# Modulation sums as multiply and add on GpSimd, four weight rows-blocks to a chunk, reduced over partitions one round later

### Which function is being tuned?

```python
def modulation(cond, w_mod, b_mod):
    m = jax.nn.silu(cond) @ w_mod + b_mod            # [1024] @ [1024, 6144] + [6144]
    return jnp.split(m[..., None, :], N_MOD, axis=-1)

def swiglu_ffn(h, w_ffn_in, w_ffn_out):              # the first block's feed-forward stage
    gate, up = jnp.split(h @ w_ffn_in, 2, axis=-1)
    return (jax.nn.silu(gate) * up) @ w_ffn_out
```

### Which lines change?

A block of `w_mod` is now two sets of 128 rows by 512 columns. GpSimd multiplies each set by its condition column into a temporary tile and adds that to an accumulator of 128 by 512, waiting for its own instruction between the steps; four blocks make a chunk of 512 outputs. The first two of the six vectors (chunks 0 to 3) are done for both conditions, with eight GpSimd instructions a block and two accumulators; the others for one, with four. One round later TensorE multiplies the accumulator's four column tiles with a column of the constant `mean` (1/1024), and VectorE scales by 1024 and adds the bias. Four blocks (chunk 4) stand in the second half of the mix outputs, the other 44 before the `gate` block of each feed-forward round. There is one accumulator per condition, which comes free when TensorE has read it.

```diff
     def modulate(self):
         ...
+        c, kp = divmod(self.mods, KD // 2)
+        c = MOD_ORDER[c]
         self.mods += 1
         block = self.weights_take("mod")
-        b, st = self.project("mod", "mod", 2, [(block.hi[:, k, :], self.context[:, k, :]) for k in range(KD)],
-                             [block.ready, self.context_ready], dve=1, dst=self.mod[:, j, :],
-                             shift=self.v_b_mod[:, j:j + 1].to_broadcast([P, 2]))
-        self.weights_done(block, st.full)
+        pair = (0, 1) if c < 2 * KD // 4 else (0,)
+        acc = [self.acc[m][(self.mods - 1) // 4 % len(self.acc[m])] for m in pair]
+        st = self.add("mod", "mod", pool=4 * len(pair), ready=latest(block.ready, self.context_ready), first=kp == 0,
+                      acc=[x[:, :] for x in acc], before=None if kp == 0 else self.mod_last,
+                      free=latest(*[self.acc_free[x.name] for x in acc]) if kp == 0 else [],
+                      terms=[[(m, block.hi[:, k, :], self.context[:, 2 * kp + k, m:m + 1]) for m in pair] for k in range(2)], tmp=self.mod_tmp[:, :])
+        self.mod_last = st.pool_done
+        self.weights_done(block, self.mod_last)
+        if kp == KD // 2 - 1:
+            self.mod_full.append((c, pair, acc, self.mod_last))
+
+    def modulation_sums(self):
+        while self.mod_full:
+            c, pair, acc, acc_done = self.mod_full.pop(0)
+            b, bank_free = self.take()
+            y = self.bank[b][:, 0:8].rearrange("p (j m) -> p j m", m=2)
+            st = self.add("mod_sum", "modsum", dve=1, bank_free=bank_free, full=self.full(b), acc_done=acc_done,
+                          sums=[(y[:, j, m:m + 1], acc[m][:, j * P:(j + 1) * P], self.mean[:, 0:1]) for j in range(4) for m in pair],
+                          ...
+            for x in acc:
+                self.acc_free[x.name] = [st.full]
+            self.mod_ready = [st.dve_done]
...
+        self.acc = [[self.place(f"mod_acc{i}", [P, HALF])] for i in range(2)]
+        self.mod_tmp = self.place("mod_tmp", [P, HALF])
...
             for j in range(KF):
+                self.modulation_sums()
+                self.modulate()
                 gate = self.weights_take(names[0])
                 ...
-                self.modulate()
...
+        elif kind == "mod":                      # on GpSimd
+            done, n = sems["mod_pool"], st.pool
+            ...
+            for k, terms in enumerate(st.terms):
+                for m, weight, column in terms:
+                    if st.first and k == 0:
+                        pool.tensor_scalar(st.tmp, weight, column, None, ALU.mult).then_inc(done, 1)
+                        w.wait_ge("mod_pool", n + 1)
+                        pool.tensor_copy(st.acc[m], st.tmp).then_inc(done, 1)
+                    else:
+                        pool.tensor_scalar(st.tmp, weight, column, None, ALU.mult).then_inc(done, 1)
+                        w.wait_ge("mod_pool", n + 1)
+                        pool.tensor_tensor(st.acc[m], st.acc[m], st.tmp, ALU.add).then_inc(done, 1)
+                    n += 2
+                    w.wait_ge("mod_pool", n)
...
+MOD_ORDER = (4, 0, 1, 2, 3, 5, 6, 7, 8, 9, 10, 11)
...
-    mods = [("mod", mod[:, :, j * P:(j + 1) * P], KD, P, False) for j in range(6 * KD)]
-    for _ in range(2):
+    mods = [("mod", mod[:, k:k + 2, c * HALF:(c + 1) * HALF], 2, HALF, False) for c in MOD_ORDER for k in range(0, KD, 2)]
+    for half in range(2):
         for j in range(KD):
             ...
-            plan.append(mods.pop(0))
+            if half == 1 and j % 2:
+                plan.append(mods.pop(0))
...
         for j in range(KF):
-            plan += column_blocks(w_in, names[0], [j * P]) + column_blocks(w_in, names[1], [FFN + j * P])
             if between:
                 plan.append(between.pop(0))
+            plan += column_blocks(w_in, names[0], [j * P]) + column_blocks(w_in, names[1], [FFN + j * P])
```

More of the change, by code:

```diff
@@ L449, in setup @@
             self.vec[:, 3, CONV5 * 12 + n * KD:CONV5 * 12 + (n + 1) * KD] for n in range(4))
-        self.mods, self.mod_ready = 0, []
+        self.mods, self.mod_ready, self.mod_full = 0, [], []
     def setup_turns(self, rows, tap_rows):
@@ L476, in modulate @@
             return
-        j = self.mods
+        c, kp = divmod(self.mods, KD // 2)
+        c = MOD_ORDER[c]
         self.mods += 1
         block = self.weights_take("mod")
-        b, st = self.project("mod", "mod", 2, [(block.hi[:, k, :], self.context[:, k, :]) for k in range(KD)],
-                             [block.ready, self.context_ready], dve=1, dst=self.mod[:, j, :],
-                             shift=self.v_b_mod[:, j:j + 1].to_broadcast([P, 2]))
-        self.weights_done(block, st.full)
@@ L484, in modulate @@
-        self.release(b, st.dve_done)
-        self.mod_ready = [st.dve_done]
+        pair = (0, 1) if c < 2 * KD // 4 else (0,)
[4 more added lines that the diff above has]
+                      terms=[[(m, block.hi[:, k, :], self.context[:, 2 * kp + k, m:m + 1]) for m in pair] for k in range(2)], tmp=self.mod_tmp[:, :])
@@ new lines, in modulate @@
+        self.mod_last = st.pool_done
[9 more added lines that the diff above has]
+                          sums=[(y[:, j, m:m + 1], acc[m][:, j * P:(j + 1) * P], self.mean[:, 0:1]) for j in range(4) for m in pair],
+                          mean_ready=self.mean_ready, dst=self.mod[:, 4 * c:4 * c + 4, 0:len(pair)], y=y[:, :, 0:len(pair)],
+                          shift=self.v_b_mod[:, 4 * c:4 * c + 4].unsqueeze(2).to_broadcast([P, 4, len(pair)]))
+            self.release(b, st.dve_done)
+            for x in acc:
+                self.acc_free[x.name] = [st.full]
+            self.mod_ready = [st.dve_done]
@@ L487, in modulated_gain @@
     def modulated_gain(self, col, gain, index, n):
-        st = self.add("mod_gain", "mod", dve=n, ready=self.mod_ready, gain=gain,
+        st = self.add("mod_gain", "modsum", dve=n, ready=self.mod_ready, gain=gain,
                       pairs=[(col[:, m, :], self.mod[:, index * KD:(index + 1) * KD, m]) for m in range(n)])
@@ L792, in first_mix_outputs @@
         assert self.cursor == end
+        self.acc = [[self.place(f"mod_acc{i}", [P, HALF])] for i in range(2)]
+        self.mod_tmp = self.place("mod_tmp", [P, HALF])
+        self.acc_free = {x.name: latest(free) for group in self.acc for x in group}
+        self.after_mod = self.cursor
         self.add("row_load", src=broadcast(a["g_post_mix"], D), dst=gain[:, :], free=latest(free), sem="in_gain")
@@ L1643, in pool_program @@
             pool.tensor_tensor(st.m["vb"][:, :, :], st.v3, st.vb_scale, ALU.mult).then_inc(done, 1)
+        elif kind == "mod":
+            done, n = sems["mod_pool"], st.pool
+            for token in latest(st.ready, st.free):
+                w.wait_ge(*token)
+            if st.before:
+                w.wait_ge(*st.before)
+            for k, terms in enumerate(st.terms):
[10 more added lines that the diff above has]
+                    w.wait_ge("mod_pool", n)
         elif kind == "prep_first":
@@ L1693, in tensor_program @@
         elif kind in ("glu_gate", "glu_up", "gate", "v", "qk", "conv_out_mm", "attn_out_mm", "ffn_gate", "ffn_up", "ffn_side",
-                      "z", "qkv", "pool", "pool_mix", "conv_mean", "mod"):
+                      "z", "qkv", "pool", "pool_mix", "conv_mean"):
             for token in st.ready:
@@ L1699, in tensor_program @@
             product(st.y, st.terms).then_inc(sems[st.full[0]], 1)
+        elif kind == "mod_sum":
+            w.wait_ge(*st.acc_done)
+            for token in latest(st.bank_free, st.mean_ready):
+                w.wait_ge(*token)
+            for y, acc, column in st.sums:
+                done = product(y, [(acc, column)])
+            done.then_inc(sems[st.full[0]], 1)
         elif kind == "toep":
@@ L2115, in vector_program @@
             dve.tensor_tensor(st.lo, st.src4, st.hi.bitcast(F32), ALU.subtract).then_inc(done, 1)
-        elif kind == "mod":
+        elif kind == "mod_sum":
             w.wait_ge(*st.full)
-            dve.tensor_tensor(st.dst, st.y, st.shift, ALU.add).then_inc(sems["mod_dve"], 1)
+            dve.scalar_tensor_tensor(st.dst, st.y, float(D), st.shift, ALU.mult, ALU.add).then_inc(sems["modsum_dve"], 1)
         elif kind == "mod_gain":
@@ L2122, in vector_program @@
             for col, scale in st.pairs:
-                dve.scalar_tensor_tensor(col, scale, 1.0, st.gain, ALU.add, ALU.mult).then_inc(sems["mod_dve"], 1)
+                dve.scalar_tensor_tensor(col, scale, 1.0, st.gain, ALU.add, ALU.mult).then_inc(sems["modsum_dve"], 1)
         elif kind == "glu_up":
@@ L2634, in schedule @@
     x1 = p.first_mix_outputs(free)
-    free = p.begin_phase(p.after_half)
+    free = p.begin_phase(p.after_mod)
     p.add("row_load", src=broadcast(a["g_post_ffn"], D), dst=p.post[:, :], free=latest(free), sem="in_post")
@@ L2639, in then @@
     def then(half_free, stored):
```

(1 more changed line is left out.)

### What did one profiled run look like?

How to read it: one execution, slowest core, us unless ns; L and a number is a source line. 1 busy time by engine, 2 the same in 40 slices (tenths; PEclk the granted TensorE clock), 3 DMA queues, 4 the chain that set the end, 5 groups by cost and what they waited for, 6 DMA issues and landing times.

```text
span 4502.9 us, 47572 instructions
## 1 busy us (share of the span) xinstructions
PE 3906.7 (87%) x19519; PEld 3232.7 (72%) x19519; DVE 2039.4 (45%) x3405; ACT 1238.5 (28%) x1911; POOL 349.2 (8%) x404
## 2 busy tenths in 40 slices
PE   7699998998498899999995996688987679999997
PEld 5577876877277788878784775578886468877875
DVE  5555254255454432433334544444455444444542
ACT  3133233233323322322223221212211222233321
POOL 1000000000000000000000000333332000000000
PEclk9889989899799999999997996799999789999998
DMA  4411112121254444434333212100001332234332
GB/s 109 81 56 55 48 51 62 44 59 46 90 181 138 157 126 123 139 116 130 97 103 112 75 64 79 59 20 20 20 10 41 111 107 80 85 108 122 102 94 70
DMA packets 419259, 381.45 MB, mean 85 GB/s; under 512 B 15854, under 2 KB 344291, under 8 KB 419044
## 3 DMA queue, kind: packets, MB, share of 16 engines
q1 hardware_dynamic: 395732, 301.65, 22.3%
q0 software_dynamic: 23312, 76.77, 5.7%
HBM read 323.63 MB, written 54.72 MB: 84 GB/s over the span
## 4 chain that ended last, share of the span: by engine, by line
PE 53%; DVE 10%; DMA 5%; ACT 3%; issue 2%; POOL 2%; POOLq 0%; SPq 0%; DVEq 0%; ACTq 0%
PE bank L1664 31%; PE bank L1745 13%; PE bank L1669 8%; DMA x<-scratch_x 2%; POOL C L1650 1%; DVE x L2257 1%; PE bank L1675 1%; DVE acc L2319 1%; DVE wlo L2085 1%; DMA x<-in_x_dram 1%; DVE bank L2254 1%; ACT whi L1863 1%; DVE T L2432 1%; DMA conv<-scratch_conv 0%; DVE A L2412 0%
## 5 line engine op out<-in xcount | busy, mean ns | idle before, releaser
L2085 DVE TENSOR_TENSOR wlo<-raw,whi 128x1024 fp32r<-128x1024 f32 (+1 forms) x421 | 504.1, 1202 | 1026.0 <-ACT whi L1863 1025.0
L1664 PE MATMUL bank<-half_hi,whi 128*128 128x512 f32 x1664 | 666.4, 401 | 30.9 <-DVE wlo L2085 16.7
L1664 PE MATMUL bank<-half_hi,wlo 128*128 128x512 f32 x1664 | 662.2, 398 | 0.0
L1664 PE MATMUL bank<-half_lo,whi 128*128 128x512 f32 x1664 | 661.3, 397 | 0.0
L1863 ACT ACTIVATE whi<-raw 128x1024 fp32r<-128x1024 f32 (+1 forms) x421 | 433.4, 1035 | 597.9 <-PE bank L1745 290.7
L1664 PE MATMUL bank<-h_hi,whi 128*128 128x512 f32 x1024 | 416.4, 407 | 3.0 <-DVE h_lo L2211 1.6
L1664 PE MATMUL bank<-h_hi,wlo 128*128 128x512 f32 x1024 | 410.0, 400 | 0.0
L1664 PE MATMUL bank<-h_lo,whi 128*128 128x512 f32 x1024 | 408.6, 399 | 0.0
L1664 PEld LDWEIGHTS bank<-half_hi,whi 128*128 128x128 f32 x1664 | 316.7, 190 | 105.4 <-DVE wlo L2085 18.1
L1664 PEld LDWEIGHTS bank<-half_lo,whi 128*128 128x128 f32 x1664 | 316.6, 190 | 73.8 <-issue 0.5
L1664 PEld LDWEIGHTS bank<-half_hi,wlo 128*128 128x128 f32 x1664 | 315.7, 190 | 71.9
(11 more groups left out here) (359 smaller groups left out, 5863.1 us busy)
## 6 DMA issues: line engine op xcount, KB each, us to landing
raw<-in_w_in_dram SPq DMA_DIRECT2D x92, 512.0 KB, 3.9
raw<-in_w_ffn_in_dram SPq DMA_DIRECT2D x88, 512.0 KB, 5.4
raw<-in_w_up_dram SPq DMA_DIRECT2D x88, 512.0 KB, 3.8
raw<-in_w_mod_dram SPq DMA_DIRECT2D x48, 512.0 KB, 3.9
raw<-in_w_ffn_out_dram SPq DMA_DIRECT2D x44, 512.0 KB, 3.8
raw<-in_w_down_dram SPq DMA_DIRECT2D x44, 512.0 KB, 3.4
scratch_x<-x POOLq DMA_DIRECT2D x24, 512.0 KB, 3.0
x<-scratch_x SPq DMA_DIRECT2D x24, 512.0 KB, 3.8
```

The source lines that it names most:

```text
L1664: done = pe.matmul(out, lhsT, rhs, start=n == 0, stop=n == len(terms) - 1)
L2085: dve.tensor_tensor(st.lo, st.raw, st.hi.bitcast(F32), ALU.subtract).then_inc(sems["weight_dve"], 1)
```

### What were the times without the change?

| | us |
|---|---|
| median of 3 runs (lowest to highest) | 4500.47 (4500.44 to 4508.01) |
| the profiled execution, its time and its span | 4504.68, 4502.9 |
| PE busy / DVE / ACT / POOL in the span | 3906.7 / 2039.4 / 1238.5 / 349.2 |
| PE busy in 1230 to 1680 (mix outputs, start of feed-forward), clock | 409.42 of 450, 0.95 |
| PE busy in 1680 to 1920 (feed-forward), clock | 239.41 of 240, 1.00 |
| POOL busy in 1680 to 1920 | 0.53 of 240 |
| first and last matmul of the modulation | 1233.2 to 2099.4 |

### What was predicted before the run?

TensorE was taken to bound the feed-forward rounds; 11 us lost in 16 rounds, 324 us instead of 340 in the other 28, and mix rounds 30 us shorter gave -36 us or a little more: 4462 us, range 4428 to 4502.

### What happened to the run time?

Slower: a run takes 2.6% more time than it did.

The changed kernel took 4619.9 us (median, 4616.64 to 4625.16) against 4500.86 us for the kernel before: a ratio of 1.0262, with a 95% interval of 1.0246 to 1.0277. It lost about 119 us. The profiled execution took 4625.16 us, its span is 4623.4 us.

A forecast was written before the change was run, and what follows sets the result against it.

The forecast's parts named there:

- The chain: Feed-forward rounds with two conditions: the next modulation load waits for GpSimd, gate and up loads behind it; 8.5 + 4.2 = 12.7 us.
- GpSimd's time for a block of `w_mod`: Estimated at 1.05 us an instruction: about 8.5 us a block for two conditions, 4.3 us for one.
- up to the end of the mix outputs: The 16 mix rounds were to get shorter by about 1.9 us each, 30 us.
- the 16 rounds with two conditions: Feed-forward stage: about 54 us per four rounds instead of 51.7, 11 us lost over 16 rounds.
- the other 28 rounds: Feed-forward rounds with one condition: about 324 us instead of 340.
- The rival I had named: GpSimd instruction with its wait takes 1.4 us: 62 us per four double rounds, some 4505 us; chance of slower 0.11.
- The 75 us that I counted for the small matmuls: TensorE: 48 modulation blocks, about 90 us, removed, 64 small matmuls, about 15 us, put back; gained if GpSimd and loads kept up.

### Why was the prediction wrong?

I forecast 4462 us, 36 us or more faster; the kernel took 4620 us, 119 us slower.

**The main cause: GpSimd needs 13.4 us for a block with two conditions, and the next modulation load, with the gate and up loads behind it, waits for that.** The chain was in the prediction, with its form: three `raw` buffers, one modulation load waiting for GpSimd, the feed-forward weights behind it on SyncE's queue. The term that failed is GpSimd's time for a block of `w_mod`, which is eight instructions where two conditions are needed and four where one is. I took 1.05 us an instruction, 8.5 us a block, near the cheapest row that the profile had (1.04 us). That row is in fact a product of a tile with columns, but with the columns broadcast as the second operand of a two-tensor instruction (`kbe<-kv,bcol`); the change uses another instruction, a multiply by a per-partition scalar, which no row showed. The change's adds took 1.26 to 1.30 us, its multiplies by a column 1.57 us alone and 2.07 to 2.42 us where VectorE's two-tile instructions ran beside them: 13.4 us a block. With 4.2 us for the load that makes 17.6 us a round instead of my 12.7 us. I had said 54 us for four such rounds against 51.7 us before; they took 71.2 us. Four times 19.5 us is 78 us, the greater part of the loss. With 71.2 us in the place of 54 us the prediction's own sum gives some 4531 us, slower than before; most of the other 89 us up to 4620 us stands in the other rows of the table below.

Cut at the ScalarE activation that follows each gate projection, the 120.5 us by which the profiled span grew come to this (two profiled executions):

| stretch | forecast, us | measured, us |
|---|---|---|
| up to the end of the mix outputs | -30 | -12 |
| on to the first feed-forward round | nothing | +18 |
| the 16 rounds with two conditions | +11 | +83 |
| the other 28 rounds | -16 | +5 |
| between the two halves | nothing | +26 |

What comes behind the stage changed by 0.3 us.

The experiments bear the main cause out: with the context's condition left out, so that each block has four instructions instead of eight, the kernel took 4538.5 us where the kernel before took 4506.0 us on the same chip: it lost 33 us instead of 119. With GpSimd doing the same arithmetic on a tile that was already in SBUF, so that no buffer waited for it, it took 4528.7 us, a loss of 23 us, and rounds took 11.1 us, except where TensorE had to sum a finished accumulator, once in four rounds.

**The rival I had named was the right one, but too small.** I said the kernel would end slower if an instruction on GpSimd took 1.4 us with its wait: 62 us for four rounds with two conditions, some 4505 us. That sum doesn't come out: 62 us instead of 54 us is 32 us more in 16 rounds, which gives some 4496 us from the prediction's own terms. A whole block came to 1.67 us per instruction, and the chain alone took back 78 us, more than the 75 us that the change was to remove.

**What the prediction left out: where GpSimd's work stands in its own queue.** The prediction put the starts of the two halves of the feed-forward stage at nothing, without a reason. GpSimd also issues the residual's loads and stores. At the start of the second half the last store is issued at 2073.93 us, only then does GpSimd begin the modulation block, and the loads of the next round come after that. The timelines of GpSimd, SyncE's queue and TensorE in the changed kernel:

```profile
2073.93 0.54 POOL L1648 DMA_DIRECT2D scratch_x<-x  x1 [6.66 <-DVE x L2306]
2074.51 1.57 POOL L1681 TENSOR_SCALAR mod_tmp<-raw,context 128x512 f32<-128x512 f32 x1
...
2080.45 0.37 SPq L1532 DMA_DIRECT2D raw<-in_w_mod_dram  x1
2080.86 1.10 SPq L1532 DMA_DIRECT2D raw<-in_w_ffn_in_dram  x2
...
2088.66 0.79 PE L1706 MATMUL bank<-half_hi,whi 128*128 128x512 f32 x1 [28.29 <-DVE wlo L2134]
```

TensorE idles 28.29 us there, and 35.7 us at the start of the first half, where the longest such waits of the kernel before were 6.5 and 7.8 us. Putting the modulation block back behind the gate and up blocks, and nothing else, gave the loads a round of slack: the longest waits for a split fell to 15.2 us in the first half and 8.7 us in the second, and the kernel took 4569.9 us, a loss of 64 us instead of 119. This run eases the stalls at the starts together with those behind the sums of the second half, so the 55 us are not split between the two.

**The rounds with one condition.** I gave the 28 rounds that need one condition 324 us, 16 us less than before. From the first to the last gate activation of the second half, 21 rounds, they took 258.6 us against 247.5 us before: slower, since after each sum on TensorE, every fourth round, GpSimd starts anew on the single accumulator, and the round behind it took 15 to 19 us instead of 11.1 us.

**What TensorE gives back.** The 75 us that I counted for the small matmuls follow from their rows, but less came out. At the last round of the mix outputs, the stage ahead of the feed-forward stage, the changed kernel was 12 us ahead (1484.2 to 1471.8 us), not 30 us; before the first modulation matmul it had been 4.7 us behind (1171.4 to 1176.0 us), for a reason that no run isolates. With one condition only, and with the modulation block back behind the gate and up blocks, nearly all rounds of the second half ran at 11.1 us, or 12.0 us with a sum, and the kernel took 4480.3 us, 26 us less than the kernel before on that chip. In the feed-forward stage TensorE idled about 22 us more there than before, 9.1 us of it in one wait for the accumulator, and its granted clock was 0.02 lower; what else holds the gain back stays open.

**TensorE's clock.** The granted clock fell from 0.98 to 0.86 in the first half of the feed-forward stage of the changed kernel. It follows the stalls: after 28 us of idling the first matmul took 0.79 us, as the lower level of 1.2 GHz has it, where 0.39 us is usual at 2.4 GHz. In the rounds with two conditions it is not a cause of its own, since TensorE, slower or not, still idled 6.25 us there until the next split was done. What it costs elsewhere was not measured.

### What carries over to other kernels?

Work that leaves a saturated engine takes its input buffer along: if that buffer's next load stands before other engines' loads on an in-order queue, the slow engine's time per block plus one load's latency becomes the period of the stage wherever it is longer than the round. Here it was 13.4 + 4.2 us, and the rounds took 17.6 us instead of 12.9 us. Compare that sum, not the engine's busy share, with the round; GpSimd looked idle at 0.53 of 240 us and was still too slow. And an engine that issues stores carries its new work behind them, so look for what the first block after each stage will stand behind.

### What did the runs show of the hardware?

On GpSimd a multiply of a 128x512 float32 tile by a column took 1.56 us at best, longer than the add of two such tiles (1.26 us at best) and 2.6 times a copy (0.60 us), although it reads one tile only. A product of such a tile with columns broadcast as a second operand took 1.04 us elsewhere in the same kernel; that form was not tried here. The Trainium skill, GPSIMD Engine Reference, section Engine selection, calls one-input elementwise work on GpSimd roughly line-rate and two-input work about twice as slow as on VectorE. The trace agrees for the add, at 1.26 us against 0.69 us for VectorE's two-tile instructions of that shape, and the copy at 0.60 us is in keeping with it; the multiply by a column, slower than the two-input add, is not.

In the 250 us with two conditions (1600 to 1850 us) 30 of 54 multiplies took 1.56 or 1.57 us, 23 took 2.07 to 2.49 us, and one took 3.47 us. The 24 longer ones all overlap VectorE's instructions with two tiles in SBUF; of the 30, 27 overlap none, and in the other three a split began before their end. In the block shown, the multiply of 2.42 us begins at 1644.17 us and overlaps two splits, from 1643.92 to 1645.16 us and from 1645.52 us on, and the one of 2.07 us at 1648.06 us overlaps a 0.70 us subtraction from 1648.08 us. VectorE's split took 1.23 us on average before and 1.27 us after in this stretch. The same page, section Key points, says that GpSimd shares its SBUF interfaces with VectorE and contends with VectorE instructions that have two SBUF inputs; the trace agrees in the times at which the multiplies are long, and no run here took the VectorE instruction away to test it.
